# A gated two-branch block on eight cores: no DMA transposes, seven more weight pieces kept, shorter rings, another ending

**Profile.** How to read it: one execution, slowest core, us unless ns; L and a number is a source line. 1 busy time by engine, 2 the same in 40 slices (tenths; PEclk the granted TensorE clock), 3 DMA queues, 4 the chain that set the end, 5 groups by cost and what they waited for, 6 DMA issues and landing times.

```text
span 1418.4 us, 29710 instructions; the slowest of 8 cores (1397.6 to 1418.4 us)
## 1 busy us (share of the span) xinstructions
PE 1349.9 (95%) x7138; PEld 647.4 (46%) x7138; DVE 1064.7 (75%) x1928; ACT 909.3 (64%) x1649; POOL 384.6 (27%) x782
## 2 busy tenths in 40 slices
PE   6889999899999999999999999999999999999995
PEld 2344444444444444544445444444444444444442
DVE  5568888768786787877778877778887787777744
ACT  4677777656776656767666677656666666567712
POOL 4154434433343232322223221022112111011101
PEclk9999999999999999999999999999999999999998
DMA  9997999999999989998999858794687744766561
GB/s 191 184 145 115 160 170 184 155 173 167 208 179 173 200 166 217 205 202 201 221 236 195 227 171 247 200 206 104 211 223 174 215 148 146 195 178 171 157 198 60
DMA packets 149974, 258.00 MB, mean 182 GB/s; under 512 B 39984, under 2 KB 40112, under 8 KB 149808
## 3 DMA queue, kind: packets, MB, share of 16 engines
q0 software_dynamic: 49392, 89.94, 43.3%
q1 hardware_dynamic: 74304, 159.86, 36.4%
q10 hardware_dynamic: 26112, 6.30, 2.5%
HBM read 301.91 MB, written 37.75 MB: 239 GB/s over the span
## 4 chain that ended last, share of the span: by engine, by line
PE 74%; DMA 9%; issue 5%; DVE 5%; ACT 3%; POOL 1%; ACTq 1%; DVEq 0%; POOLq 0%; SPq 0%
PE PS L415 56%; PE PS L410 6%; PE PS L413 5%; DMA WF<-wpk 5%; DMA WR<-wpk 2%; PE PS L433 2%; PE PS L482 1%; DMA KTT<-KT 1%; PE PS L479 1%; PE PS L456 1%; PE PS L470 1%; POOL WF L1769 1%; DMA wbf<-WF 1%; PE PS L444 1%; ACT L684 1%
## 5 line engine op out<-in xcount | busy, mean ns | idle before, releaser
L415 PE MATMUL PS<-HT,WF 128*128 128x512 bf16 x3584 | 828.5, 380 | 8.7 <-DVE XR L1152 3.9
L415 PEld LDWEIGHTS PS<-HT,WF 128*128 128x128 bf16 x3584 | 343.4, 98 | 392.7 <-issue 18.9
L1769 POOL DMA_DIRECT2D WF<-wpk x305 | 168.9, 560 | 246.0 <-PE PS L415 159.8
L1811 POOL TENSOR_SCALAR SMALL<-SMALL 128x4 f32<-128x4 f32 (+1 forms) x101 | 23.5, 233 | 528.7 <-DVE SMALL L1269 404.8
L1168 DVE SCALAR_TENSOR_TENSOR XC<-XA,PAR,XC 128x512 f32<-128x512 f32 x192 | 134.6, 747 | 1.3 <-DVE MSK L1360 0.2
L415 PE MATMUL PS<-SGB,WF 128*128 128x512 bf16 x512 | 114.8, 383 | 2.3 <-DVE SGB L1297 2.3
L415 PE MATMUL PS<-SG,WF 128*128 128x512 bf16 x512 | 112.9, 379 | 0.1
L1269 DVE TENSOR_REDUCE SMALL<-JNK 128x4 f32<-128x512 f32 x64 | 43.8, 685 | 84.5 <-ACT JNK L758 84.5
L1813 POOL TENSOR_TENSOR SMALL<-SMALL,NHALF 128x4 f32<-128x4 f32 (+1 forms) x101 | 95.4, 944 | 15.0
L1204 DVE TENSOR_TENSOR_SCAN BB<-KEEP,BB 128x512 f32<-128x512 bf16 x64 | 78.3, 1223 | 18.9 <-ACT BB L684 18.9
L728 ACT ACTIVATE KTT<-PS 128x512 bf16<-128x512 bf16 x40 | 23.7, 592 | 90.6 <-PE PS L444 90.6
(11 more groups left out here) (136 smaller groups left out, 2248.2 us busy)
## 6 DMA issues: line engine op xcount, KB each, us to landing
WF<-wbf SPq DMA_DIRECT2D x335, 256.0 KB, 4.4
WF<-wpk POOLq DMA_DIRECT2D x305, 256.0 KB, 9.5
XR<-x SPq DMA_DIRECT2D x58, 512.0 KB, 7.8
wbf<-WF SPq DMA_DIRECT2D x80, 256.0 KB, 7.7
y<-XR SPq DMA_DIRECT2D x30, 512.0 KB, 6.0
HT<-xt POOLq DMA_DIRECT2D x28, 256.0 KB, 9.8
WR<-wpk POOLq DMA_DIRECT2D x8, 256.0 KB, 23.6
GA<-xt SPq DMA_DIRECT2D x2, 512.0 KB, 6.6
```

The lines of the kernel that those rows point to most:

```text
L415: ins = pe.matmul(ps[:, :], W[0][:, k * 128:(k + 1) * 128], src, start=k == 0, stop=k == 7)
L1769: pool.dma_start(out=W[:, :], in_=dram["wpk"][p["k"]]).then_inc(sem, 16)
```

**Old kernel.**

| | before |
|---|---|
| median of 3 runs | 1425.04 us (1421.34 to 1498.72) |
| profiled execution | 1420.05 us |
| span of its slowest core | 1418.4 us (cores: 1397.6 to 1418.4) |
| TensorE busy | 1349.9 us (95%) |
| VectorE busy | 1064.7 us (75%) |
| ScalarE busy | 909.3 us (64%) |
| GpSimd busy | 384.6 us (27%) |
| DMA | 258.00 MB, mean 182 GB/s |
| casting loads WF<-wpk | 305 of 256.0 KB |
| loads of stored pieces WF<-wbf | 335 of 256.0 KB |
| DMA transposes | 24 + 24 |

**Reference program.**

```python
def reference(x, w_in, ...):
    h = rms_norm(x, norm_g[l])
    z = h @ w_in[l]                                  # (B,S,IN_COLS)
    xa, ga, q, f_pre, i_in, gb, gm = jnp.split(z, SPLITS, axis=-1)
    # branch A: conv of width 4, then h_t = a_t h_{t-1} + sqrt(1-a_t^2) (i_t x_t)
    xa = causal_depthwise_conv(xa, conv_w[l], conv_b[l])
    ya = rg_lru(xa, rg_wx[l], rg_bx[l], rg_wa[l], rg_ba[l], rg_lambda[l])
    ya = ya * jax.nn.silu(ga)
    out_a = ya @ proj_a[l]
    # branch B: S_t = diag(f_t) S_{t-1} + k_t v_t^T ; o_t = S_t^T q_t * scale, in chunks
    lb = lb_all[l]
    f = lb + (1.0 - lb) * jax.nn.sigmoid(f_pre.astype(jnp.float32))
    log_f = jnp.log(f)
    k = 1.0 - f
    qh = jax.nn.silu(q.astype(jnp.float32))
    o = hgrn2_chunked(heads(qh), heads(k), heads(i_in.astype(jnp.float32)), heads(log_f))
    o = rms_norm(o, hg_norm_g[l]).reshape(bsz, s, HG_WIDTH).astype(x.dtype)
    yb = o * jax.nn.silu(gb)
    out_b = yb @ proj_b[l]
    # gated merge, one output projection, last norm
    g_a, g_b = jnp.split(jax.nn.sigmoid(gm + b_merge[l]), N_BRANCH, axis=-1)
    x = x + (g_a * out_a + g_b * out_b) @ w_out[l]
    return rms_norm(x, final_norm_g)
```

**Modification.** DT, the tile from which transposes went to the DMA queues, is gone: TensorE makes them in all tiles, ScalarE copies the turned keys out of PSUM, and the ONT buffers are gone. KEPT goes from 8 pieces to 15, with one semaphore for each part. XC goes from 4 buffers to 2; AA, MM and BB from 3 to 2; GI from 2 to 1. In the last two blocks of rows, the inverse root is made on ScalarE (Ln, then Exp) with its table loaded ahead, the rows multiplied by the last norm's gain go to another buffer (XG), and the very last store is issued on ScalarE's queue. The order of the operations in the slots of every engine is another one throughout; that part of the diff, some 1,500 lines, is left out.

```diff
@@ -44,8 +43,11 @@
 PIECES = [(n, m) for n in FM for m in range(8)] + [(n, e) for n in TM for e in range(8)]
 PIDX = {ne: k for k, ne in enumerate(PIECES)}
 NP = len(PIECES)
-KEPT = {PIDX["i", g]: g for g in range(4)}
-KEPT.update({PIDX["wo", g]: 4 + g for g in range(4)})
+
+KEPT_PARTS = [[PIDX["i", g] for g in range(4)], [PIDX["wo", g] for g in range(4)], [PIDX["wo", g] for g in range(4, 8)],
+              [PIDX["q", 0]], [PIDX["f", 0]], [PIDX["q", 1]]]
+KEPT = {k: slot for slot, k in enumerate(k for part in KEPT_PARTS for k in part)}
+PART_OF = {k: n for n, part in enumerate(KEPT_PARTS) for k in part}
 PLAN = (3, 3, 0, 4, 2, 4, 3, 1, 4, 2, 3, 4, 3, 4, 2, 3)
 STORE = {k: PLAN[n % len(PLAN)] for n, k in enumerate(k for k in range(NP) if k not in KEPT)}
 
...
@@ -331,25 +330,25 @@
         ATT = ring("ATT", 2, [128, 4, 128], BF16)
         ONB = ring("ONB", 2, [128, 4, 128], BF16)
         KTT = ring("KTT", 2, [128, 4, 128], BF16)
-        ONT = ring("ONT", 2, [128, 4, 128], BF16)
         ST = ring("ST", 2, [128, 3, 128], F32)
         SBF = ring("SBF", 2, [128, 4, 128], BF16)
         DG = ring("DG", 4, [128, 128], F32)
         XR = ring("XR", 3, [128, D], F32)
         XA = ring("XA", 2, [128, 3 + TT], F32)
-        XC = ring("XC", 4, [128, TT], F32)
+        XC = ring("XC", 2, [128, TT], F32)
         XCB = ring("XCB", 2, [128, TT], BF16)
-        GI = ring("GI", 2, [128, TT], F32)
-        AA = ring("AA", 3, [128, TT], F32)
-        MM = ring("MM", 3, [128, TT], F32)
+        GI = sb("GI", [128, TT], F32)
+        AA = ring("AA", 2, [128, TT], F32)
+        MM = ring("MM", 2, [128, TT], F32)
         SS = ring("SS", 3, [128, TT], F32)
-        BB = ring("BB", 3, [128, TT], F32)
+        BB = ring("BB", 2, [128, TT], F32)
         EP = ring("EP", 3, [128, TT], BF16)
         s = Sems(es, nc)
 
         CST = TST[:, 0:2, :].rearrange("p a b -> p (a b)")
         XF = [F[:, :, :].rearrange("p c t -> p (c t)").bitcast(F32)[:, h * D:(h + 1) * D] for F in (GA, GB) for h in range(2)]
         XL = [HT[0][:, 4 * g:4 * g + 4, :].rearrange("p c t -> p (c t)").bitcast(F32) for g in range(2)]
+        XG = [HT[1][:, 4 * g:4 * g + 4, :].rearrange("p c t -> p (c t)").bitcast(F32) for g in range(2)]
         xv = dram["x"].rearrange("(n j p) d -> n j p d", j=4, p=128)
         yv = dram["y"].rearrange("(n j p) d -> n j p d", j=4, p=128)
         CS = [slice(n * 128, (n + 1) * 128) for n in range(4)]
...
-                        pe.wait_ge(s.st[(n - 1) % 2], ST_END[n - 1])
-                    for i in range(4):
-                        ins = pe.transpose(PS[6][:, :].bitcast(BF16)[:, CS[i]], KT[n % 3][:, CS[i]], IDB[:, :])
-                    ins.then_inc(s.kt, 1)
+                pe.wait_ge(s.k, n + 1)
+                if n == 0:
+                    pe.wait_ge(s.cst, 3)
+                else:
+                    pe.wait_ge(s.st[(n - 1) % 2], ST_END[n - 1])
+                for i in range(4):
+                    ins = pe.transpose(PS[6][:, :].bitcast(BF16)[:, CS[i]], KT[n % 3][:, CS[i]], IDB[:, :])
+                ins.then_inc(s.kt, 1)
 
             def scores(n):
 
...
-                if n // 8 < DT:
-                    pe.wait_ge(s.ktt, KT_END[n])
-                else:
-                    pe.wait_ge(s.dkt[n % 2], 16 * ((n - 8 * DT) // 2 + 1))
-                    if n >= 1:
-                        pe.wait_ge(s.st[(n - 1) % 2], ST_END[n - 1])
+                pe.wait_ge(s.ktt, n + 1)
...
             def gate_in(n):
                 act.wait_ge(s.bd, 2 * n + 1)
-                after(act, s.xg, n - 1)
+                after(act, s.xg, n)
                 if n == 0:
                     act.wait_ge(s.late, 6)
-                act.activation(GI[n % 2][:, :], PS[4][:, :], AF.Tanh, bias=dp(72 + n % 8), scale=0.5).then_inc(s.gi, 1)
+                act.activation(GI[:, :], PS[4][:, :], AF.Tanh, bias=dp(72 + n % 8), scale=0.5).then_inc(s.gi, 1)
 
             def gate_rec(n):
                 act.wait_ge(s.bd, 2 * n + 2)
-                after(act, s.h, n - 2)
-                act.activation(AA[n % 3][:, :], PS[4][:, :], AF.Tanh, bias=dp(80 + n % 8), scale=0.5).then_inc(s.aa, 1)
+                after(act, s.h, n - 1)
+                act.activation(AA[n % 2][:, :], PS[4][:, :], AF.Tanh, bias=dp(80 + n % 8), scale=0.5).then_inc(s.aa, 1)
 
             def log_f(n):
                 act.wait_ge(s.eva, EVA["f", n // 8, n % 8])
-                after(act, s.eq, n - 2)
-                after(act, s.ek, n - 2)
-                act.activation(BB[n % 3][:, :], SS[n % 3][:, :], AF.Ln, bias=dp(8 + n % 8), scale=dp(40 + n % 8)).then_inc(s.lnb, 1)
+                after(act, s.eq, n - 1)
+                after(act, s.ek, n - 1)
+                act.activation(BB[n % 2][:, :], SS[n % 3][:, :], AF.Ln, bias=dp(8 + n % 8), scale=dp(40 + n % 8)).then_inc(s.lnb, 1)
 
...
             def keys(n):
                 L = KTT[n % 2]
                 after(act, s.kv, n - 1)
-                if n // 8 < DT:
-                    act.wait_ge(s.kt, KT_END[n])
-                    act.activation(L[:, :, :].rearrange("p h d -> p (h d)"), PS[6][:, :].bitcast(BF16)[:, 0:512], AF.Copy).then_inc(s.ktt, 1)
-                else:
-                    act.wait_ge(s.k, n + 1)
-                    act.dma_start(out=L[:, :, :], in_=KT[n % 3][:, :], transpose=True).then_inc(s.dkt[n % 2], 16)
+                act.wait_ge(s.kt, n + 1)
+                act.activation(L[:, :, :].rearrange("p h d -> p (h d)"), PS[6][:, :].bitcast(BF16)[:, 0:512], AF.Copy).then_inc(s.ktt, 1)
...
-            def turn(n):
-                if n // 8 >= DT:
-                    act.wait_ge(s.onb, n + 1)
-                    after(act, s.yb, n - 1)
-                    act.dma_start(out=ONT[n % 2][:, :, :], in_=ONB[n % 2][:, :, :].rearrange("p h v -> p (h v)"), transpose=True).then_inc(s.dot[n % 2], 16)
-
...
@@ -789,12 +736,26 @@
                 act.activation(JNK[:, :], XL[j - 2][:, h * 512:h * 512 + 512], AF.Square, scale=D ** -0.5, accum_out=SMALL[:, c0:c0 + 1]).then_inc(s.fla, 1)
                 junk_of[0] = (s.fla, 2 * (j - 2) + h + 1)
 
+            def last_root(j):
+
+                c0 = 32 + 2 * (j - 2)
+                r = SMALL[:, c0 + 1:c0 + 2]
+                act.wait_ge(s.rl, j - 1)
+                act.wait_ge(s.fla, 2 * (j - 2) + 2)
+                act.activation(r, r, AF.Ln, bias=SMALL[:, c0:c0 + 1]).then_inc(s.lr, 1)
+                act.wait_ge(s.lr, 2 * (j - 2) + 1)
+                act.activation(r, r, AF.Exp, scale=-0.5).then_inc(s.lr, 1)
+
+            def last_table():
+
+                act.activation(SMALL[:, 47:48], EPSC[:, :], AF.Ln)
+
             def last_scale(j, h):
                 r = SMALL[:, 33 + 2 * (j - 2):34 + 2 * (j - 2)]
-                act.wait_ge(s.rl, 3 * (j - 2) + 3)
-                act.wait_ge(s.fl, 2 * (j - 2) + h + 1)
+                act.wait_ge(s.lr, 2 * (j - 2) + 2)
+                act.wait_ge(s.fl, j + h - 1)
                 sg = slice(512 * h, 512 * h + 512)
-                act.activation(XL[j - 2][:, sg], XL[j - 2][:, sg], AF.Copy, scale=r).then_inc(s.fin_a, 1)
+                act.activation(XG[j - 2][:, sg], XG[j - 2][:, sg], AF.Copy, scale=r).then_inc(s.fin_a, 1)
 
...
+            last_root(3)
             last_scale(3, 1)
+            act.wait_ge(s.fin_a, 3)
+            act.dma_start(out=yv[NTILES - 1, 3, :, 512:D], in_=XG[1][:, 512:D]).then_inc(s.stl[3], 16)
 
...
-                    if last_rows(t, j):
-                        dve.wait_ge(s.fla, 2 * (j - 2) + h + 1)
-                        dve.tensor_tensor(X[:, sl], X[:, sl], FNG[:, sl], ALU.mult).then_inc(s.fl, 1)
+                    if last_rows(t, j) and (j, h) != (3, 0):
+                        dve.wait_ge(s.evd, EVD[g])
+                        dve.tensor_tensor(XG[j - 2][:, sl], X[:, sl], FNG[:, sl], ALU.mult).then_inc(s.fl, 1)
...
             def out_b(n):
-
                 m, G = n % 8, SGB[n // 8 % 2]
-                if n // 8 < DT:
-                    dve.wait_ge(s.eva, EVA["gb", n // 8, m])
-                    dve.wait_ge(s.ot, n + 1)
-                    dve.scalar_tensor_tensor(G[:, m, :], PS[5][:, :].bitcast(BF16)[:, 0:512], par(P_HG), G[:, m, :], ALU.mult, ALU.mult).then_inc(s.yb, 1)
-
-            def out_b_turned(n):
-
-                m, G = n % 8, SGB[n // 8 % 2]
-                if n // 8 >= DT:
-                    dve.wait_ge(s.eva, EVA["gb", n // 8, m])
-                    dve.wait_ge(s.dot[n % 2], 16 * ((n - 8 * DT) // 2 + 1))
-                    dve.scalar_tensor_tensor(G[:, m, :], ONT[n % 2][:, :, :].rearrange("p h v -> p (h v)"), par(P_HG), G[:, m, :], ALU.mult, ALU.mult).then_inc(s.yb, 1)
+                dve.wait_ge(s.eva, EVA["gb", n // 8, m])
+                dve.wait_ge(s.ot, n + 1)
+                dve.scalar_tensor_tensor(G[:, m, :], PS[5][:, :].bitcast(BF16)[:, 0:512], par(P_HG), G[:, m, :], ALU.mult, ALU.mult).then_inc(s.yb, 1)
...
-            r = SMALL[:, 35:36]
-            dve.wait_ge(s.rl, 6)
```

(142 more changed lines are left out.)

1111 lines of the change are left out of this document (332 added, 779 removed).

**Forecast.** The prediction took TensorE as the bound between about 850 and 1300 us. Its terms, 10.6 - 2.3 - 2.3 - 5 - 1.5 + 2, gave +1.5 us on 1420 us profiled; it forecast 1424 us, range 1402 to 1441 us.

**Effect.** Change in run time: -0.83%.

The kernel after takes 1412.33 us (median of 6, 1408.38 at the least) and the kernel before 1426.24 us over its 6 executions: the ratio is 0.9917, with a 95% interval of 0.9892 to 0.9941. Timed a second time, the kernel after took 1412.4 us and the ratio was 0.9934 (0.9902 to 0.9967). So it is 0.7 to 0.8% faster.

What follows compares the result with a forecast made beforehand.

Steps and rivals of the forecast that it cites:

- the sum: Whole kernel: 10.6 - 2.3 - 2.3 - 5 - 1.5 + 2 = +1.5 us on a profiled execution of 1420 us.
- a way to 1412 us: Before 850 us: all 8.5 us of weight waits and as much of other short waits go, giving about 1412 us.
- 48 sets of transposes add 10.6 us where TensorE is full: Tiles 5 to 7: 48 sets of four matmuls at 0.22 us each add 10.6 us, nearly all in TensorE's packed stretch.
- The two waits for DMA transposes, 2.3 us each, come back: TensorE's waits for the transposed keys and, near the end, for the turned rows are given back, 2.3 us each.
- 5 of 8.5 us of weight waits go, as seven more pieces are kept: Weight loads: seven more kept pieces end their reloads in every later tile, removing 5 of 8.5 us of waits.
- The ending gives 1.5 us, by the roots: At the end: GpSimd's addition and power, 0.72 and 1.37 us, become two short ScalarE operations, about 1.5 us less.
- 2 us for shorter rings: Decay and recurrence buffers: shorter rings tie ScalarE and VectorE closer, guessed to cost 2 us with the new order.

**Why the prediction was right, and where its steps were not.**

It forecast 1424 us, in effect no change, in a range of 1402 to 1441 us. The kernel took 1412.33 us against 1426.24 us, a ratio of 0.9917 (0.9892 to 0.9941). The range holds it, but there is a small gain, and the sum had +1.5 us. It also named a way to 1412 us: the kept pieces and the new order would take 17 us of short waits away before 850 us. That the time came out at 1412 us is in part luck: before 850 us the mean core won 7.7 us, not 17, and the rest came from a stage near the end and from the ending, 3.7 and 3.5 us. The order did what could be told apart; the kept pieces' part isn't settled.

The main cause of the small gain is the new order of the work in the engines' programs, with the new ending beside it; of the named parts, the transposes on TensorE are a loss. In the traces the mean core takes 7.2 us less. The order wins 5.2 us between 410 and 500 us, 3.7 us in the last tile before the output projection, and 3.9 us spread over the other early stages and the short one behind 500 us; the ending wins 3.5 us behind the last matmul. Against that stand 5.0 + 2.8 us in tiles 5 to 7, where the transposes were added, and 1.4 us between 590 and 850 us that is not clear of the spread. That the order made the first two gains is shown by taking the other parts away: the stage between 410 and 500 us takes 84.4 us with the old eight kept pieces too, and 89.6 us or more wherever the old order stands; the last tile's stage takes 43.5 us in the new order and 48.2 us in the old with the transposes on TensorE; and long rings in place of short ones leave the mean of cores 4 to 7 within 0.4 us. Which of the moved operations made each gain wasn't tried one by one, and the new order wasn't tried with the DMA transposes.

- *48 sets of transposes add 10.6 us where TensorE is full.* Right in size. A chunk of four sets takes 41.5 us in tiles 5 to 7 after and 40.6 before, the difference near 4 x 0.216 = 0.86 us; the stage between 850 and 1250 us, with 36 of the sets (7.8 us), went from 410.7 us on the quickest cores to 417.3 us on all.
- *The two waits for DMA transposes, 2.3 us each, come back.* The first did: the group after it, the projection ga of tile 5, head 2, went from 3.7 us (median core) to 2.2. The second came back in part at its own group, the first pb group of the last tile: 4.9 us before (median core), 3.1 with the transposes on TensorE in the old order, 1.8 in the new. But the stage around it takes 47.2 us before, 48.2 us with the transposes on TensorE in the old order, and 43.5 us in the new: the stage got shorter only with the order.
- *5 of 8.5 us of weight waits go, as seven more pieces are kept.* The size agrees on the slowest core (8.5 to 2.6 us), the cause doesn't. In the kernel after with only eight kept pieces the same waits were 1.8 us as the mean of cores 4 to 7, against 6.9 us before and 3.5 and 2.7 us in two executions with fifteen; and fifteen pieces are waited for longer at their first use (5.5 and 4.2 us against 3.4 before, and 3.3 with eight). Cores 4 to 7 took 1397.9 us with eight pieces and 1400.3 us with fifteen; against the kernel before timed beside each, 4.6 and 8.4 us less. The worth of the seven pieces stays open. The bigger cost of weight traffic was not in the waits for weights at all: it went through GpSimd's roots and VectorE's norm, and showed as a wait for VectorE. On one core of the kernel before, a store of 10 us held a load in GpSimd's program, the load held the root behind it, the root VectorE, and TensorE stood 2.9 us; the group of matmuls there took 4.8 us on the median core, and 1.7 us on all cores in the kernel after.
- *The ending gives 1.5 us, by the roots.* Mis-sized: 3.5 us. The sum had the two GpSimd operations of the chain and left out that VectorE, in place, waited for ScalarE's sums between the last evictions, which is 1.2 us.
- *2 us for shorter rings.* Not seen: with long rings cores 4 to 7 took 1398.3 us as the mean, with short ones 1397.9 us.
- *What the sum left out.* It had no term for the order. It reckoned the transposes as if TensorE's time was their only price. With the transposes alone put on TensorE in the kernel before, it took 1484.8 us, 56.5 us more than before as the mean of cores 4 to 7; with ScalarE's copy of the keys moved three slots later, 1438.8 us, 19.1 us more. So one copy three slots too early cost about 37 us. Between 900 and 1250 us ScalarE on core 5 had stood 83.0 us in 15 waits at that copy; with the copy moved, 57.7 us in 8. An eviction and a state input started behind the copy, 0.5 and 1.0 us after its start. The Trainium skill, TensorE: Matmul & The Clock Gate, section "Architectural detail: the array is 16× 32×32, not 1× 128×128", calls the queues of ScalarE and VectorE strictly first-in, first-out; by that rule whatever stands behind the copy waits too, and the trace agrees.
- *The clock.* The sum had no term for it either. Short stretches with a granted clock of 0.5, one of which is shown in the last section, add up to 7.3 us for the mean core before and 3.0 us after, from the start of tile 1 to the output projection of the last tile. Half of the difference, about 2 us, is an estimate of what the higher clock can have given back at most, inside the gains above.

**What to carry to other kernels.**

When work moves from one unit to another, cost the order as well as the work: ask in which slot each engine issues, waits for and uses the moved operation, since an operation that needs less (a DMA transpose that needed the keys alone) may stand earlier than its substitute can. When a row says that TensorE waits for VectorE, follow it back to its end; here it began with the store of a weight piece, behind VectorE and GpSimd. And time the same group on every core before judging a small change: a gain of 7 us in the mean lies beside a spread of 20 us between the cores.

**What the runs showed of the hardware that was not expected.**

The cores of one execution end up to 21 us apart (1397.6 to 1418.4 us before). In the kernel after, all eight take the same time in most stages (84.4 us between about 410 and 500 us, 417.3 us between about 850 and 1250 us, 43.5 us in the last tile before the output projection). Nearly all of its spread of 19 us arises in three stages before 850 us: 161.8 to 164.9 us in the first, which is tile 0, 241.8 to 248.2 us in the next, up to about 410 us, and 251.5 to 261.3 us in the one from about 590 to 850 us. Where it was followed in those stages, on core 4, it began with weight pieces that were stored and loaded; the other cores weren't followed.

A stall cost a second time here, by the clock. On core 6 of the kernel before, TensorE stood 2.9 us before the group that began at 495.69 us. The windows around it (busy us of PE, PEld, DVE, ACT, POOL, then the granted clock):

```profile
490.00:496.80 6.80, 3.94 (x20) 1.62 (x18) 2.54 (x5) 2.82 (x6) 3.61 (x7) 1.00 0.57 137
496.90:500.30 3.40, 3.40 (x13) 1.49 (x11) 3.18 (x9) 3.40 (x7) 2.17 (x5) 0.51 1.06 322
500.30:510.00 9.70, 9.70 (x50) 4.53 (x49) 9.70 (x18) 4.32 (x9) 1.85 (x6) 1.00 0.68 128
```

For 3.4 us behind the stall the granted clock was 0.51, the level of 1.2 GHz, though TensorE was busy all the time; then it was 1.00 again. From the start of tile 1 to the output projection of the last tile such stretches add up to 17.1 us on this core, 13.7 us on the slowest and none on core 7, which ended at 1398.1 us. The mean core has 7.3 us of them before, 3.0 us after, and 3.4 us in the second execution of after.
